# Pads of 32 and 64 bytes between the on-chip buffers of a two-layer hybrid encoder trunk

## What was changed

A helper allocates a buffer that nothing reads or writes, and is called four times: 16 words (64 bytes a partition) before w_raw, 8 words (32 bytes) ahead of everything on the right, 16 words before c_act on the right, 16 words before q_scale on the left. All else is the same.

```diff
         def sb(stack, name, shape, dt=F32, side="left"):
             return stack.enter_context(nc.sbuf_tensor(name, shape, dt, side=side))
+        def pad(stack, name, words, side="left"):
+            sb(stack, "pad_" + name, [P, words], side=side)
...
         x = sb(root, "x", [P, TT, D])
         y = sb(root, "y", [P, TT, D])
+        pad(root, "weights", 16)
         w_raw = [sb(root, f"w_raw{i}", [P, 2048]) for i in range(2)]
         w_hi = [sb(root, f"w_hi{i}", [P, 2048], F32R) for i in range(2)]
         w_lo = [sb(root, f"w_lo{i}", [P, 2048], F32R) for i in range(2)]
...
         ada_stack = root.enter_context(ExitStack())
+        pad(ada_stack, "top", 8, side="right")
 
         ada_pair = sb(ada_stack, "ada_raw", [P, 2, KD, 256], side="right")
         ada_both = sb(ada_stack, "ada_acc", [P, 2, 256], side="right")
         ada_raw, ada_acc = [ada_pair[:, i] for i in range(2)], [ada_both[:, i] for i in range(2)]
         ada_sum = sb(ada_stack, "ada_sum", [P, 4], side="right")
         ada_summed = sem("ada_summed")
+        pad(ada_stack, "operands_right", 16, side="right")
         c_act = sb(ada_stack, "c_act", [P, KD], side="right")
...
+        pad(root, "operands", 16)
         q_scale = sb(root, "q_scale", [P, 2, TT])
```

## What the kernel has to compute

```python
c_act = jax.nn.silu(c)
for i in range(DEPTH):                                   # DEPTH = 2
    mod = c_act @ ada_w[i] + ada_b[i]
    sh_m, sc_m, gt_m, sh_f, sc_f, gt_f = [m[:, None, :] for m in jnp.split(mod, 6, axis=-1)]
    h = rms_norm(x, sandwich_g[i, 0]) * (1 + sc_m) + sh_m
    if i % 2 == 0:
        y = mla_mixer(h, cos, sin, mla_w_in[j], ...)     # low-rank q and kv, rotary key, block-causal softmax
    else:
        y = gdn_mixer(h, gdn_w_in[j], ...)               # short conv, chunked gated delta rule
    x = x + gt_m * rms_norm(y, sandwich_g[i, 1])
    h = rms_norm(x, sandwich_g[i, 2]) * (1 + sc_f) + sh_f
    y = jnp.square(jax.nn.relu(h @ ffn_w1[i])) @ ffn_w2[i]     # 1024 -> 4096 -> 1024
    x = x + gt_f * rms_norm(y, sandwich_g[i, 3])
```

## The kernel as it stood

| what | value |
|---|---|
| three runs | 1444.79, 1430.05, 1445.7 us; median 1444.79 |
| profiled execution | 1425.55 us, span 1423.6 us, mean granted TensorE clock 0.979 |
| TensorE (PE) busy | 1340.1 us, 94% |
| TensorE weight load (PEld) busy | 1100.6 us, 77% |
| VectorE (DVE) busy | 803.2 us, 56% |
| ScalarE (ACT) busy | 549.6 us, 39% |
| GpSimd (POOL) busy | 100.0 us, 7% |

### Its profile

One profiled execution on the slowest core, in us unless ns is written; L12 is line 12 of the kernel. 1 busy time (PEld: TensorE's weight loads), 2 busy tenths in 40 slices (PEclk: granted clock), 3 DMA queues, 4 the chain that ended last, 5 costly groups with the idle time before them and its releaser, 6 DMA issues.

```text
span 1423.6 us, 16650 instructions
## 1 busy us (share of the span) xinstructions
PE 1340.1 (94%) x6703; PEld 1100.6 (77%) x6703; DVE 803.2 (56%) x1185; ACT 549.6 (39%) x806; POOL 100.0 (7%) x89
## 2 busy tenths in 40 slices
PE   2787998989999999998999999999989999999998
PEld 2676656878888888887788888888778888888886
DVE  5955577677666666656466774323565334343343
ACT  5464444454132231336567621132464223132241
POOL 0321000010000000012001310002010000000002
PEclk9897999999999999999999999999999999999999
DMA  8545213416737366441423223113113413224121
GB/s 264 170 121 180 87 60 112 155 45 222 236 119 236 119 236 214 141 120 30 148 75 93 61 69 105 30 59 119 60 59 91 147 59 118 89 75 133 59 89 59
DMA packets 150760, 166.11 MB, mean 117 GB/s; under 512 B 22670, under 2 KB 125212, under 8 KB 150428
## 3 DMA queue, kind: packets, MB, share of 16 engines
q1 hardware_dynamic: 148508, 164.92, 36.3%
q10 hardware_dynamic: 2176, 0.13, 0.1%
HBM read 157.96 MB, written 7.08 MB: 116 GB/s over the span
## 4 chain that ended last, share of the span: by engine, by line
PE 73%; DVE 5%; ACT 2%; issue 2%; DMA 1%; POOL 0%; ACTq 0%; POOLq 0%; SPq 0%; DVEq 0%
PE bank L181 22%; PE bank L183 21%; PE bank L182 21%; PE bank L1712 1%; PE bank L1683 1%; PE bank L1710 1%; DVE w_lo L176 1%; PE bank L1618 1%; DMA lt<-ke_kept 1%; PE bank L1686 0%; PE bank L360 0%; DVE y L2052 0%; PE bank L1715 0%; PE bank L1757 0%; PE bank L1741 0%
## 5 line engine op out<-in xcount | busy, mean ns | idle before, releaser
L176 DVE TENSOR_TENSOR w_lo<-w_raw,w_hi 128x2048 fp32r<-128x2048 f32 (+2 forms) x74 | 164.7, 2228 | 69.8 <-ACT w_hi L171 69.7
L181 PE MATMUL bank<-h_hi,w_lo 128*128 128x512 f32 (+1 forms) x464 | 189.2, 408 | 12.0 <-DVE h_lo L625 6.7
L171 ACT ACTIVATE w_hi<-w_raw 128x2048 fp32r<-128x2048 f32 (+2 forms) x74 | 136.1, 1843 | 129.6 <-PE bank L183 88.6
L182 PE MATMUL bank<-h_lo,w_hi 128*128 128x512 f32 (+1 forms) x464 | 178.5, 385 | 0.0
L183 PE MATMUL bank<-h_hi,w_hi 128*128 128x512 f32 (+1 forms) x464 | 178.4, 385 | 0.0
L1348 ACT ACTIVATE mlp_relu<-bank 128x512 f32<-128x512 f32 x64 | 38.3, 599 | 287.2 <-PE bank L183 287.2
L181 PE MATMUL bank<-w_hi,mlp_u_lo 128*128 128x512 f32 x320 | 126.4, 395 | 0.0
L183 PE MATMUL bank<-w_hi,mlp_u_hi 128*128 128x512 f32 x320 | 125.3, 392 | 0.0
L182 PE MATMUL bank<-w_lo,mlp_u_hi 128*128 128x512 f32 x320 | 124.7, 390 | 0.0
L1394 DVE TENSOR_TENSOR mlp_usq<-mlp_relu 128x512 f32<-128x512 f32 x64 | 44.2, 691 | 131.2 <-ACT mlp_relu L1348 131.2
L181 PEld LDWEIGHTS bank<-h_hi,w_lo 128*128 128x128 f32 x464 | 90.2, 194 | 27.3 <-DVE h_lo L618 7.1
(11 more groups left out here) (403 smaller groups left out, 2706.1 us busy)
## 6 DMA issues: line engine op xcount, KB each, us to landing
w_raw<-in_ffn_w SPq DMA_DIRECT2D x64, 1024.0 KB, 5.4
ada_raw<-in_ada_w SPq DMA_DIRECT2D x44, 1024.0 KB, 7.8
w_raw<-in_gdn_w_in SPq DMA_DIRECT2D x16, 1024.0 KB, 5.7
w_raw<-in_mla_w_o SPq DMA_DIRECT2D x4, 1024.0 KB, 5.4
w_raw<-in_gdn_w_o SPq DMA_DIRECT2D x4, 1024.0 KB, 5.2
w_raw<-in_mla_w_in SPq DMA_DIRECT2D x4, 640.0 KB, 7.2
x<-in_x SPq DMA_DIRECT2D x4, 512.0 KB, 6.8
v_tok<-in_ada_w SPq DMA_DIRECT2D x2, 1024.0 KB, 10.6
```

Of the source, the lines that this page charges most:

```text
L171: act.activation(hi_of(n)[:, 0:size[n]], w_raw[n % 2][:, 0:size[n]], ACT.Copy).then_inc(w_hi_ready, 1)
L176: dve.tensor_tensor(lo_of(n)[:, 0:size[n]], w_raw[n % 2][:, 0:size[n]], hi_of(n)[:, 0:size[n]].bitcast(F32), ALU.subtract).then_inc(w_lo_r ...
L181: pe.matmul(ps, s_lo, m_hi, start=first, stop=False)
L182: pe.matmul(ps, s_hi, m_lo, start=False, stop=False)
```

## Timing with the edit

Faster: a run takes 1.2% less time than it did.

| | median us | lowest to highest | runs |
|---|---|---|---|
| before | 1436.73 | 1429.09 to 1445.7 | 6 |
| after | 1414.09 | 1411.09 to 1416.34 | 6 |

The ratio is 0.9881, with a 95% interval of 0.9839 to 0.9924: faster by 1.2%, within 0.8 to 1.6%. The profiled execution after took 1413.24 us (1425.55 before), at a mean granted clock of 0.982 (0.979 before).

A forecast was written before the change was run, and what follows sets the result against it. TensorE, 94% busy, was taken to bound the kernel; 8.1 us from products with w stationary and some 2 us from the attention's made 10 us, 0.7%. With times before at two levels, it predicted 1432 us, 1417 to 1442.

The forecast's parts named there:

- TensorE bounds the kernel, so shorter products reach the end: Whole kernel: TensorE is 94% busy with almost no idle time between these products, so nearly all of 10 us reaches the end.
- The passes over the weights: VectorE's and ScalarE's passes: they hardly differ between w_hi and w_first, and are off the path.
- The term for h over w_hi and w_lo: Products of 512 columns with w stationary: 1680 of them, at 4.8 ns each, give 8.1 us.
- The reason, that w goes from byte 0 to byte 64 within 128: Weights w_hi and w_lo: byte 0 of 128 is slow, 233.6 ns a product; w_first's byte 64 is fast, 228.5 ns.
- The attention's 2 us: Attention's one-pass products, about 450 at 233 ns: operands go from byte 32 to 64, giving some 2 us, an estimate.
- Almost nothing is left to win: Products with w_hi moving and mlp_u stationary: already at 229.1 ns each, so almost no gain there.
- The slower way: Roughly 2,800 small products: const, ones and sq move; if each loses 5 ns, 14 us back, 1449 us; slower by over 1%: 0.05.
- The absolute time: Whole kernel: 1435 us from the upper level before (1444.8), 1420 from the lower; 1432 us predicted, 1417 to 1442.

## Review

### Why the prediction was right in direction and too small

**Main cause of the measured outcome.** In the six groups of the table, TensorE's one-pass products of 512 columns start on average every 227 to 228 ns when the moving and the stationary operand lie at the same address modulo 256, and every 229 to 234 ns at the other differences that occur there (32, 64, 128, 192, 224). The change brought w_hi and w_lo to the same place modulo 256 as h, h_last and mlp_u (192 for all; before, 128 against 64). With w moved 128 bytes off that place and every operand still at byte 64 within 128, the kernel took 1427.8 us, ratio 0.9997 to the kernel before: nothing gained. With all of them at byte 0 within 128, at equal addresses modulo 256, it took 1413.25, ratio 0.9888: everything gained. Of the 22.6 us between the medians about 12 come from these distances; some 7 more come from executions before in which, it seems, TensorE stood at the lower clock for longer (clock events), and the rest goes with the granted clock, both as told below.

**TensorE bounds the kernel, so shorter products reach the end: right.** PE's busy time fell by 14.6 us, the profiled span by 12.3, and no other engine's work changed by 1 us. PE was busy for 94% of the span before and after. The passes over the weights hardly differ, as predicted: 2309 ns for a 128x2048 tile into w_lo and 2292 into w_first_lo on VectorE, 1907 into w_hi and 1908 into w_first_hi on ScalarE, in the trace before. Of the chain, VectorE's passes into w_lo hold 1% before and after.

**The term for h over w_hi and w_lo, 1680 products at 4.8 ns, 8.1 us: right in size.** The two distances that the prediction read, 233.6 and 228.5 ns, differ by 5.1, which would be 8.6 us. The mean went from 233.3 to 227.8 ns, and over the 1543 of these products that are followed by another start within 300 ns at the full clock in both traces, the sum fell by 8.0 us.

**The reason, that w goes from byte 0 to byte 64 within 128: wrong.** This is the step that failed. The trace before had w at byte 0 slow and w_first at byte 64 fast, both under h at byte 64, and the prediction took the weights' own byte for the cause. The two placements differed as well in their distance to h, and nothing in that comparison tells the two apart. The experiment with w moved 128 bytes does: it keeps every operand at byte 64 within 128, which is all that the prediction's rule asks for, and h over w took 232.3 ns and not 227.8. That the change gained at all is luck: pads chosen for byte 64 within 128 happened to bring w to h's place modulo 256 as well, and pads of 48 words on the left, as good by that rule, gained nothing.

**The attention's 2 us: wrong, for that reason.** The change put its operands at byte 64 too, but at 64 modulo 256, with w at 192. Its products stayed at 233 ns, and the sum over them moved by 0.3 us. They fell to 228 in the two experiments in which the difference was 0.

**"Almost nothing is left to win" with w moving over mlp_u: mis-sized.** It was 229.3 ns, taken as the floor since it was close to w_first's 228.5; the floor is 226.8. Over the 960 products this gave 2.3 us, and w_first and w_last over mlp_u another 0.6. The other one-pass products, the attention's among them, gave 1.0. So the terms that were read too low and too high nearly cancel: about 12 us by distances, against 10 forecast.

**The slower way, 5 ns on each of the 2,800 small products because const, ones and sq move: did not happen.** The prediction had const going from byte 32 to 96; it goes from 0 to 64 (84096 before, 84160 after). Sums over ones and sq stood at 240 and 241 ns for one before and after, the transposes that read const and xn at 272 in both.

**The absolute time, 1432 forecast and 1414 measured.** The prediction saw two levels in the kernel before, 1430 and 1445 us, and put the new time between what either gives, 1420 and 1435. All six runs after were at the lower. In a later set of 32 runs of the kernel before, the three at 1445 to 1447 us had a granted clock of 0.964 to 0.966, and the other 29, at 1424 to 1431, had 0.974 to 0.980. Three of the six runs before lie at 1443 to 1446 us. Their clocks aren't known, but by the later set they look like clock events, and some 7 of the 22.6 us between the medians come from them (the three lower ones, mean 1429.6, lie 15.5 us above the median after). The kernel with the two left pads alone still had such events, by time and clock four times in ten, and the one with all operands at byte 0 once (1430.19 us at 0.966), so equal addresses don't abolish them. That the six runs of the changed kernel had none isn't shown to be the pads' doing.

**What the distances leave over.** Between the three faster runs before and the median after lie 15.5 us, 3 to 4 more than the 12 us of the distances. Runs at the same granted clock, though from two sets, hardly show that remainder: at 0.978, ten of the later runs of the kernel before have a mean of 1427.4 us and three of the changed kernel 1415.6, 11.8 us apart. For the kernel with all operands at byte 0, where the attention gains too, the distances add up to 14.7 us; its median lies 14.9 below the kernel before in the later set, and three of its runs at 0.978 have a mean of 1413.9 us, 13.5 less. So what is left over goes in the main with the granted clock: the trace after has 50.8 us at the lower level and the one before 60.3, in part in other places, and at half the granted clock those 9.5 us are worth up to 4.7, an estimate.

**What stays open.** Whether the placement has a part in the granted clock wasn't tried. Nor does the rule cover three small groups of 44 pairs each. w_last moving over the delta rule's output, both at 64 modulo 256 in the kernel before and with the right pads alone, took 231.2 ns, and 226.7 after the change. w_first moving over h_mla, both at 64 with the right pads alone, took 230.6. And w moving over low, 64 above it with the right pads alone, took 231.9. What in the chip makes the difference, and whether a difference of 16 bytes or of 512 matters, wasn't tried.

### What to carry to other kernels

Where back-to-back float32r products of 512 columns with a weight load each (6703 loads to 6703 matmuls here) bound a kernel, try to give the moving and the stationary buffer the same start address modulo 256, for every pair that meets; pads of 16 words were worth 12 us of 1430 here, just under 1%. Read the allocator's addresses rather than count them, and tabulate distances from start to start over the trace, since a difference of 6 ns hides in a duration of 390. When a trace offers a fast and a slow placement, list all that differs between them, the distance to the partner too, before naming the cause.

### What the runs showed of the hardware

- A difference of 64 doesn't act alike both ways: with the moving operand 64 above the stationary one the table has 229.2 to 229.3 ns, with it 64 below (192) 233.3 to 233.7. In the first case w is always the moving operand and in the second always the stationary one, so that the sign alone makes it isn't shown. The 229.3 is itself a mean of unlike steps: with w moving over mlp_u in the kernel before, 228.8 ns pass from hi·hi to the next product's first part, 231.5 from there to the second part and 227.4 from that to hi·hi, and after the change 227.0, 226.6 and 226.9.
- With equal addresses, moving the common place changed no large group by more than 1.3 ns: equal addresses at 64 (h over w_first and w_last before, 227.5 ns), 128 (h over w with all operands at byte 0 within 128, 227.6) and 192 (h over w after, 227.8) are alike, and w_first and w_last over mlp_u took 228.0 and 228.2 at 64, 226.9 at 128 and 226.9 to 227.5 at 192.
- Two kinds of float32 product kept their time: the sums that read ones and sq took 240 to 241 ns and the transposes that read const and xn 272 ns in the kernels before and after and in those with 48 words and at byte 0. For the transposes the difference was 64, 0, 128 and 0 in these four; for the sums it was 128 in all, so only their common place was tried.
- What the document calls one-pass, a float32r product, took about a quarter of the time of a float32 product for each column: in the changed kernel h over w starts every 227.8 ns for 512 columns, and inv over lt, float32, every 108 to 109 ns for 64, which is 0.44 against 1.7 ns a column.
- At a granted clock of 0.50 float32r products of 512 columns start every 427 ns: nine of h_mla over w in 3.84 us in the kernel before, from 65.03 to 68.87 us, where the difference is 32.
- The granted clock can stay at the lower level for 30 us while TensorE is busy throughout (busy 30.50 of 30.50 us, granted clock 0.50, 122 matmuls), in the kernel with the left pads alone. It fell there 1.1 us after an idle stretch of 1.88 us ended; in the changed kernel it fell at the same place, after 2.40 us idle, and was back after 3.4 us. The runs of the left-pad kernel with clocks of 0.970 to 0.972 have a median of 1424.2 us, those at 0.978 to 0.979 one of 1413.5, so such an event costs about 11 us.
- The time follows the granted clock closely from run to run: of the kernel before, ten runs at 0.978 have a mean of 1427.4 us and three at 0.980 one of 1425.2. Differences of 2 or 3 us between kernels mean little unless the clocks are compared too.
